# A trunk step of two layers: the norm factors applied behind the projections instead of ahead of them

### What is the reference?

```python
def _rmsnorm(x, g):
    xf = x.astype(jnp.float32)
    y = xf * lax.rsqrt(jnp.mean(xf * xf, axis=-1, keepdims=True) + NORM_EPS)
    return (y * g.astype(jnp.float32)).astype(x.dtype)

def _swiglu(h, w1, w3, w2):
    return (jax.nn.silu(h @ w1) * (h @ w3)) @ w2

for l in range(DEPTH):      # DEPTH = 2; sh, sc, g: shift, scale, gate from the conditioning
    h = _rmsnorm(x, W["norms"][l, 0]) * (1 + sc1) + sh1
    x = x + 0.5 * g1 * _swiglu(h, W["ffn_w1"][l, 0], W["ffn_w3"][l, 0], W["ffn_w2"][l, 0])
    h = _rmsnorm(x, W["norms"][l, 1]) * (1 + sc2) + sh2
    ...
    x = x + g2 * m.astype(x.dtype)           # m: mixer of h (attention and RWKV; then differential attention)
    h = _rmsnorm(x, W["norms"][l, 2]) * (1 + sc3) + sh3
    x = x + 0.5 * g3 * _swiglu(h, W["ffn_w1"][l, 1], W["ffn_w3"][l, 1], W["ffn_w2"][l, 1])
return _rmsnorm(x, W["final_norm"]), ...
```

### What was edited?

The operand of a sublayer's projection is `x` times the scale column of each feature, without the norm factor of the token. It is split into high and low parts tile by tile (`high`, `low`) in the stage ahead, as soon as a tile of `x` is updated. The 8 x 2 shift columns stand as columns 640 and 641 of the operand, so the second matmul of each pair in `up` and `in` slabs has 322 columns. The norm's sums are taken behind the first slab (`norm_sums`), the spreading behind the second (`norm_spread`), and a copy of the spread factors goes to SBUF (`spread_r`). Each `up` and `in` slab is then multiplied by these factors on its way out of PSUM by VectorE, and the shift is added: in `up` in SiLU's bias and in a VectorE operation, in `in` by ScalarE in place. The operand of `out` lies in another tile (`o_hi_t`, `o_lo_t`). The final norm works as before. Unused tables are dropped.

```diff
-        h_hi, h_hi_f = sb_two("h_hi", [P, DT, TOK], F32R, F32)
-        h_lo, h_lo_f = sb_two("h_lo", [P, DT, TOK], F32R, F32)
+        h_hi, h_hi_f = sb_two("h_hi", [P, DT, HT], F32R, F32)      # HT = TOK + 2
+        h_lo, h_lo_f = sb_two("h_lo", [P, DT, HT], F32R, F32)
...
-            return pp[(norm_at[k] + 2) % 4]
+            return pp[(norm_at[k] + (3 if k < NORMS - 1 else 2)) % 4]
...
-            sp.wait_ge(m_used, COLUMNWISE * DT + RING)
...
+            def high(k, t):                                         # ScalarE
+                if t == 0:
+                    nc.scalar.activation(h_hi[:, :, TOK:HT], mod[:, mod_at(l, 3 * s):mod_at(l, 3 * s) + DT, :], ACT.Copy).then_inc(n_shift, 1)
+                for a, b, g in SEGS:
+                    ins = nc.scalar.activation(h_hi[:, t, a:b], x[:, t, a:b], ACT.Copy, scale=mod[:, mod_at(l, 3 * s + 1) + t, g:g + 1])
+                ins.then_inc(n_hi, 1)
+            def norm(k):
+                root(k)
+                act.wait_ge(n_spread, k + 1)
+                nc.scalar.activation(spread_r[:, 0:LAT], norm_pair(k)[:, 0, :], ACT.Copy)
+                nc.scalar.activation(spread_r[:, LAT:TOK], norm_pair(k)[:, 1, 0:CTX], ACT.Copy).then_inc(n_copied, 1)
...
+                if i == 0:
+                    act.wait_ge(gate_acc, 2 * DT + 3)
+                    split_hi(0, n0)
+                    act.wait_ge(m_taken, COLUMNWISE * DT // 4 + 2)
+                    act.wait_ge(mod_fin, 1)
+                    for t in range(DT):
+                        high(0, t)
+                    split_hi(0, n0 + 1)
...
-                            nc.scalar.activation(silu_t, pp[(n0 + 2 * e) % 4][:, :, 0:HALF], ACT.Silu).then_inc(silu_done, 1)
+                            if first and e == 0:
+                                norm(norm_before[key])
+                                nc.scalar.preload_act_table(ACT.Silu)
+                            act.wait_ge(up_raw, 2 * i + (h0 + e + 1))
+                            for a, b2, g in SEGS:
+                                ins = nc.scalar.activation(silu_f[:, a:b2], silu_f[:, a:b2], ACT.Silu, bias=shifted[:, e, 0, g:g + 1])
+                            ins.then_inc(silu_done, 1)
...
                         if before_norm(i):                          # down and out
                             act.wait_ge(pair_free, n0 + j + 1 + RING)
+                            if norm_after(i) < NORMS - 1:
+                                high(norm_after(i), j)
...
+            def low(k, t):                                          # VectorE
+                ...
+                dve.wait_ge(n_hi, DT * k + t + 1)
+                for a, b, g in SEGS:
+                    ins = nc.vector.scalar_tensor_tensor(out=h_lo[:, t, a:b], in0=x[:, t, a:b],
+                                                         scalar=mod[:, mod_at(l, 3 * s + 1) + t, g:g + 1],
+                                                         in1=f32(h_hi[:, t, a:b]), op0=ALU.mult, op1=ALU.subtract)
+                ins.then_inc(n_lo, 1)
+            def scaled_slab(dst, ps, e, m, factor=1.0):
+                nc.vector.tensor_scalar(shifted[:, e, m, :], ps[:, 1, HALF:HALF + 2], factor, None, ALU.mult)
+                return nc.vector.tensor_tensor(dst, ps[:, :, 0:HALF], spread_t, ALU.mult)
...
-                            nc.vector.tensor_tensor(prod_t, silu_t, pp[(n0 + 2 * e + 1) % 4][:, :, 0:HALF],
-                                                    ALU.mult).then_inc(pair_free, 2)
+                            scaled_slab(silu_t, pp[(n0 + 2 * e) % 4], e, 0).then_inc(up_raw, 1)
+                            dve.wait_ge(slab_used, 4 * i + (n0 + 2 * e + 2 + RING))
+                            scaled_slab(prod_t, pp[(n0 + 2 * e + 1) % 4], e, 1).then_inc(pair_free, 2)
+                            ...
+                                ins = nc.vector.scalar_tensor_tensor(out=prod_f[:, a:b2], in0=prod_f[:, a:b2], scalar=shifted[:, e, 1, g:g + 1],
+                                                                     in1=silu_f[:, a:b2], op0=ALU.add, op1=ALU.mult)
...
+                        if before_norm(i) and norm_after(i) < NORMS - 1 and j:     # down and out
+                            low(norm_after(i), j - 1)
...
                     for w, v in ((hi, xh), (hi, xl), (lo, xh)):     # TensorE, slab()
                         for c in range(2):
-                            ins = nc.tensor.matmul(ps[:, c, 0:HALF], w, v[:, k, c * HALF:(c + 1) * HALF],
+                            n = HALF + (2 if c and shift else 0)
+                            ins = nc.tensor.matmul(ps[:, c, 0:n], w, v[:, k, c * HALF:c * HALF + n],
...
-                        two_slabs(n0, norm_before[key])
-                        slab(0, n0 + 2, kts, k0, xh, xl, None)
-                        slab(0, n0 + 3, kts, k0, xh, xl, None)
+                        slab(0, n0, kts, k0, xh, xl, tile_ready, (), shift)
+                        norm_sums(kk)
+                        slab(0, n0 + 1, kts, k0, xh, xl, None, (), shift)
+                        norm_spread(kk)
+                        slab(0, n0 + 2, kts, k0, xh, xl, None, (), shift)
+                        pe.wait_ge(n_copied, kk + 1)
+                        slab(0, n0 + 3, kts, k0, xh, xl, None, (), shift)
```

More of the change, by code:

```diff
@@ L129, in tables @@
     return base.astype(np.float32), attn.astype(np.float32), rwkv.astype(np.float32)
-BASE_W, ATTN_W, RWKV_W = 512, 2561, 1600
+BASE_W, ATTN_W, RWKV_W = 384, 1921, 1600
+HT = TOK + 2
 def build(nc, T):
@@ L163, in build @@
         eps = sb("eps", [P, 16])
-        small = sb("small", [P, 32])
+        small = sb("small", [P, 48])
+        spread_r = sb("spread_r", [P, TOK])
         pall = ctx.enter_context(nc.psum_tensor("banks", [P, 8, 512], F32))
         pp = [pall[:, 2 * i:2 * i + 2, :] for i in range(4)]
[L168 to L173, removed]
+        ident, mean_d, blk = (base[:, i * P:(i + 1) * P] for i in range(3))
+        cos, sin = attn[:, 0:512], attn[:, 512:1024]
+        band = attn[:, 1024:1920]
+        turn_sign = attn[:, 1920:1921]
         g_hi = hidden[:, 0:8, :]
@@ L176, in build @@
         mod_ring = work[:, 0:RING * DT * W].rearrange("p (s k w) -> p s k w", s=RING, k=DT)
-        silu_t = work[:, 4096:4736].rearrange("p (a b) -> p a b", a=2)
-        prod_t = work[:, 4736:5376].rearrange("p (a b) -> p a b", a=2)
+        silu_f, prod_f = work[:, 4096:4736], work[:, 4736:5376]
+        silu_t, prod_t, spread_t = (a.rearrange("p (a b) -> p a b", a=2) for a in (silu_f, prod_f, spread_r[:, :]))
         sq_acc = work[:, 5376:6016]
         sq_t = (work[:, 4096:4736], work[:, 4736:5376])
-        rt5 = work[:, 6016:6021]
+        rt5 = small[:, 40:45]
+        shifted = small[:, 32:40].rearrange("p (e m g) -> p e m g", e=2, m=2)
+        o_hi_t, o_lo_t = hidden[:, 8:16, :], hidden[:, 16:24, :]
         def col(i, n=1):
@@ L317, in sections_at, with loop_and_last @@
             return ([up] if j == min(b, 1) and up is not None else []) + ([own] if j == DT - 1 and own is not None else [])
[L319 to L323, removed]
+        def loop_and_last(eng, turns, turn, first):
+            if first:
+                turn(0, False, True)
+            with eng.Fori(1 if first else 0, turns - 1) as i:
+                turn(i, False, False)
+            turn(turns - 1, True, False)
         cols3 = cols[:, :].unsqueeze(2)
@@ L2165, in stage @@
                 ahead = LOOKAHEAD(i)
-                if key in norm_before:
-                    norm(norm_before[key])
-                if FRESH(i) and (kind, l % 2) != ("out", 1):
+                if i == 0:
[6 more added lines that the diff above has]
+                    split_hi(0, n0 + 1)
+                elif FRESH(i) and (kind, l % 2) != ("out", 1):
                     split_hi(0, n0)
@@ L2172, in stage, with turn @@
                     h0 = hid[key]
-                    nc.scalar.preload_act_table(ACT.Silu)
-                    def turn(i, last):
+                    if key not in norm_before:
+                        nc.scalar.preload_act_table(ACT.Silu)
+                    def turn(i, last, first):
                         for e in range(2):
@@ L2218, in stage @@
                             split_hi(0, n0 + j + 2)
[L2219 to L2222, removed]
+                        if j == 0:
+                            norm(norm_before[key])
+                        act.wait_ge(pair_free, n0 + j + 1 + RING)
+                        own = l % 2 or j < A_OWN
+                        for a, b2, g in SEGS:
+                            if own:
+                                dst = big[:, j if l % 2 else A_ORDER[j], a:b2]
+                            else:
+                                dst = praw[j % 2][:, 1:513] if g == 0 else praw[j % 2][:, 515:643]
+                            ins = nc.scalar.activation(dst, dst, ACT.Identity, bias=shifted[:, j % 2, 0, g:g + 1],
+                                                       scale=SCALE if l % 2 and j < CH else 1.0)
```

(79 more changed lines are left out.)

169 lines of the change are left out of this document (59 added, 110 removed).

### Where does the old version spend its time?

One profiled execution on the slowest core, in us unless ns is written; L12 is line 12 of the kernel. 1 busy time (PEld: TensorE's weight loads), 2 busy tenths in 40 slices (PEclk: granted clock), 3 DMA queues, 4 the chain that ended last, 5 costly groups with the idle time before them and its releaser, 6 DMA issues.

```text
span 3162.5 us, 65085 instructions
## 1 busy us (share of the span) xinstructions
PE 2965.2 (94%) x28421; PEld 2838.0 (90%) x28421; DVE 1594.0 (50%) x2398; ACT 928.4 (29%) x1579; POOL 0.2 (0%) x4
## 2 busy tenths in 40 slices
PE   7699999999789887999999999999999889999998
PEld 7699999998577767999999999999998669999997
DVE  3446464656655554555555655464543765232324
ACT  1221212324543332321212321212322763212222
POOL 0000000000000000000000000000000000000000
PEclk6799999999788898999999999999999989999998
DMA  6244444331000003244444344444342002222221
GB/s 214 78 116 129 124 132 112 95 88 32 4 5 5 6 5 87 81 131 116 113 134 120 87 121 126 119 127 124 98 120 65 19 14 67 80 72 75 73 73 60
DMA packets 396627, 272.79 MB, mean 86 GB/s; under 512 B 13547, under 2 KB 374150, under 8 KB 396294
## 3 DMA queue, kind: packets, MB, share of 16 engines
q1 hardware_dynamic: 396422, 269.77, 30.4%
HBM read 257.67 MB, written 4.06 MB: 83 GB/s over the span
## 4 chain that ended last, share of the span: by engine, by line
PE 87%; DVE 7%; ACT 3%; issue 2%; DMA 1%; SPq 0%; ACTq 0%; DVEq 0%
PE banks L2556 68%; PE banks L2580 2%; PE banks L2511 2%; PE banks L1722 2%; PE banks L887 1%; PE banks L2587 1%; PE banks L1774 1%; PE banks L881 1%; PE banks L870 1%; DVE h_lo_as_f L1467 1%; DVE big L2354 1%; PE banks L769 1%; DMA raw<-ffn_w 1%; PE banks L2566 1%; PE banks L956 1%
## 5 line engine op out<-in xcount | busy, mean ns | idle before, releaser
L2556 PE MATMUL banks<-h_hi,w_hi 128*128 128x320 f32 x3600 | 821.9, 309 | 11.4 <-DVE w_lo L2253 10.9
L2556 PE MATMUL banks<-h_hi,w_lo 128*128 128x320 f32 x3600 | 820.9, 309 | 0.0
L2556 PE MATMUL banks<-h_lo,w_hi 128*128 128x320 f32 x3600 | 820.5, 309 | 0.0
L2556 PEld LDWEIGHTS banks<-h_hi,w_hi 128*128 128x128 f32 x3600 | 602.4, 188 | 12.3 <-issue 11.7
L2556 PEld LDWEIGHTS banks<-h_lo,w_hi 128*128 128x128 f32 x3600 | 602.5, 188 | 0.0
L2556 PEld LDWEIGHTS banks<-h_hi,w_lo 128*128 128x128 f32 x3600 | 602.1, 188 | 0.0
L2556 PE MATMUL banks<-big_as_f32r,w_hi 128*128 128x320 f32 x2816 | 529.1, 309 | 4.5 <-DVE w_lo L2253 3.5
L2253 DVE TENSOR_TENSOR w_lo<-raw,w_hi 128x1024 fp32r<-128x1024 f32 x333 | 399.3, 1219 | 214.8 <-ACT w_hi L2130 214.1
L2130 ACT ACTIVATE w_hi<-raw 128x1024 fp32r<-128x1024 f32 x333 | 341.4, 1049 | 442.4 <-DMA raw<-ffn_w 287.2
L2556 PEld LDWEIGHTS banks<-big_as_f32r,w_hi 128*128 128x128 f32 x2816 | 441.5, 188 | 6.3 <-DVE w_lo L2253 4.3
L2398 DVE TENSOR_TENSOR work<-work,banks 128x640 f32<-128x640 f32 x88 | 72.3, 821 | 612.2 <-PE banks L2556 597.1
(11 more groups left out here) (333 smaller groups left out, 2598.4 us busy)
## 6 DMA issues: line engine op xcount, KB each, us to landing
raw<-ffn_w SPq DMA_DIRECT2D x272, 512.0 KB, 5.1
work<-mod_w SPq DMA_DIRECT2D x136, 512.0 KB, 3.7
raw<-w_in_c SPq DMA_DIRECT2D x24, 512.0 KB, 3.8
raw<-w_in_ab SPq DMA_DIRECT2D x21, 512.0 KB, 4.1
w_hi_as_f<-mod_w SPq DMA_DIRECT2D x8, 512.0 KB, 4.7
raw<-w_out_ab SPq DMA_DIRECT2D x8, 512.0 KB, 5.2
work<-big SPq DMA_DIRECT2D x64, 64.0 KB, 2.6
raw<-w_out_c SPq DMA_DIRECT2D x8, 512.0 KB, 5.6
```

Source lines behind the costliest of these rows:

```text
L2556: ins = nc.tensor.matmul(ps[:, c, 0:HALF], w, v[:, k, c * HALF:(c + 1) * HALF], start=(k == 0 and w is hi and v is xh), stop=(k == kts - 1 ...
```

### How fast was the old version?

| | |
|---|---|
| time, median of 3 | 3151.97 us (3149.65 to 3170.47) |
| the profiled execution, its own time | 3164.28 us |
| its span in the trace | 3162.5 us, mean granted TensorE clock 0.948 |
| TensorE (PE) busy | 2965.2 us, 94% |
| VectorE (DVE) busy | 1594.0 us, 50% |
| ScalarE (ACT) busy | 928.4 us, 29% |
| chain of work that ended last | PE 87%, DVE 7%, ACT 3%, issue 2% |

### What did the forecast say?

The prediction took the kernel to be bound by TensorE where the change acts, its chain of waits broken only at the norms. 37 + 15 - 5 - 3 = 44 us took 3151.97 to about 3108 us, 8 times in 10 between 3088 and 3135.

### Faster or slower?

The edit saved 1.0% of the run time.

The kernel after takes 3125.54 us, the median of 6 runs (3116.05 to 3138.13); the kernel before takes 3154.01 us over 6 runs. The ratio is 0.9899, with a 95% interval of 0.9875 to 0.9924. The profiled execution took 3132.38 us, with a span of 3130.6 us against 3162.5.

The account below looks back on a forecast made before the run.

Parts of the forecast that it names:

- Five norms: At each of five norms a 24.93 us gap becomes 17.5, 7.4 us less, part of it clock; 37 us gained in all.
- Norm 0: The stretch from 88.31 to 136.17, 47.9 us, was estimated to fall to 33 us, so 15 less.
- a slab wholly at half clock: At norm 0 the first slab may run at half clock; the stretch was estimated at 33 us.
- Two more columns: 322 columns in half the matmuls of 221 `up` and `in` slabs, 24 x 0.9 ns each, cost TensorE about 5 us.
- the strongest way to slower: 642-column tiles and 322-column matmuls over 2% slower, or every pair about 0.8 us late from VectorE; either costs over 60 us.
- VectorE's added work: About 2 us more per pair of slabs; longer `in` tails into attention and some later `down` starts cost 3 us in all.
- The stated ways to slower: Matmuls over 2% slower, or VectorE making every pair late; either gives about 3175 us; slower by over 1%: chance 0.07.

### Why was the prediction right in its direction and range, and off in its terms?

The forecast was 3108 us, between 3088 and 3135, faster by over 1% with a chance of 0.74. Measured were 3125.54 us and a ratio of 0.9899 (0.9875 to 0.9924). The direction and the range held, and the gain is clear of noise, though not that it is over 1%; it was 28 us by the medians and 32 by the spans, not 44. That the time lies inside the range is in part luck: both gains and both costs were put too low, and the errors cancel for the most part. The main cause of the gain is the one that was argued: the norm's chain of sums, root, reciprocal and spreading no longer stops TensorE. With sums and spreading put back ahead of the first slab, and root and reciprocal first in their queues, while operands stay split beforehand and factors stay behind the products, none of the gain was left in the time: 3165.37 us, ratio 1.0017 (0.9999 to 1.0036). Over five norms the stretch from the last slab to the end of the next stage was then 709.4 us, against 709.2 before and 674.5 after. What that kernel still gains at norm 0, it loses for the most part to slower slabs and later `down` stages. Outside the mixers (the attention and RWKV parts, whose time varies from run to run) its span was 3.6 us below that of the kernel before, where the kernel after is 32.5 below.

- **Five norms, 37 us forecast, 44.0 measured** (34.7 net of the slower slabs). The forecast counted the sums and the spreading at the durations that they had in the gap, 0.88 and 2.51 us. Between slabs they take 0.77 and 1.11 us, at a granted clock of 1.00, and five times these 1.5 us are about the 7 us that were missed. The part that makes operands ready in time is small: with the chain back in the path, the kernel lost 34.9 of the 44.0.
- **Norm 0, 15 us forecast, 21.5 measured** (19.9 net). The mechanism held: the low parts start when the gates are in, and the third slab begins at 113.69 us in place of 136.17. The two slabs with sums and spreading were put at 33 us and took 26.6 (87.14 to 113.69). The first slab took 8.86 us at a granted clock of 0.81; a slab wholly at half clock had been feared. Where the sums stand matters little here: with sums, root, reciprocal and spreading put ahead, the stretch to the end of the `up` stage took 127.4 us against 126.5 (146.4 before).
- **Two more columns, 5 us forecast, 22.1 measured: the term that was mis-sized.** It took the streaming of two columns, 0.9 ns a matmul, and left the operand tiles' new step of 642 columns only to the strongest way to slower (slabs over 2% slower, for over 60 us). The price there was wrong as well: 2% of 221 slabs of 7.04 us are 31 us, not over 60. A steady slab went from 7.040 to 7.140 us. With 322 columns alone in the kernel before, tiles 640 wide, it took 7.120 and the kernel was slower by a factor of 1.0064 (1.0043 to 1.0084). With tiles of 642 and 320 columns it took 7.093, with tiles of 656 and 322 columns 7.093 too. So both parts cost, the columns nearly four times what was forecast. The Trainium skill, TensorE: Matmul & The Clock Gate, section "Back-to-back issue gap", writes the spacing of isolated matmuls as N/2.4 + 2.5 ns. By that, an estimate, two columns are 0.8 ns. The slabs here, where each matmul has a weight load and follows at once, disagree: they lose 3.3 ns for each matmul of 322 columns.
- **VectorE's added work, 3 us forecast, about 12 measured.** That it keeps up in `in` was right (90.90 of 152 us busy). What the longer tails into the mixers cost is not shown: the first mixer was 3.8 us longer and the second 3.2 shorter, and the two together vary from 639 to 654 us between runs. What was under-sized is the `down` stages that start later: the three behind blocks with late weights took 148.4 us in place of 136.1. The chain on VectorE and ScalarE from the landing of the weights to the last operand tile is 6.95 us long at one of them in place of 4.7, which makes 6.7 us over the three. The weights also land later, 4.4 us over the three: their loads are issued 0.9 us later against the end of the block, and two of them take longer. The remaining 1.3 us are TensorE's low clock behind the third, 0.82 granted in place of 1.00. Scaling the product before splitting the weights didn't help there (3141.69 us, ratio 0.9933); both stand on the same engines, in series.
- **Not foreseen:** the smaller table at the start lands 2.4 us sooner, and the first modulation columns are done 1.2 us sooner; no run isolates this.

The two gains were under-sized by 13.5 us and the two costs by 26.4; with the 1.2 us of the start that is 44 + 13.5 + 1.2 - 26.4 = 32.3. The stated ways to slower didn't happen: the slabs were slower by 1.4%, not by over 2%, and in steady state TensorE doesn't wait for VectorE (152.17 of 152.20 us busy in the first `in` stage).

### What carries over to other kernels?

A chain of tiny steps across engines between two dense stretches cost its own length and then the clock behind it; a factor that is the same for a whole column of the product can go behind the product, and the chain under the first slabs, where it is nearly free. What is attached to the operand for this is paid in every matmul: measure one slab with the new shape and the new step before counting it as columns over rate. Where an epilogue grows by steps that wait for each other on two engines, look at the handovers where something is late already, not at the busy share.

### What did the runs show of the hardware?

- The spacing of 320-column fp32r matmuls with a weight load each is 146.7 ns at a step of 640 columns (2560 bytes) from tile to tile, the same at every position of a slab within 1 ns; with operand tiles whose step is not a multiple of 256 bytes (642 or 656 columns) it varies from 140 to 159 ns by position. The pattern repeats from slab to slab, and with 656 columns every four tiles.
- In the kernel before with 322 columns in the first matmul of each pair, the 320-column matmuls slowed down as well: the next one started 148.4 ns behind them on average, and 148.1 ns behind those of 322 columns.
- Ten 128-column fp32 matmuls took 2.50 us at a granted clock of 0.50 and 1.11 us at 1.00, a factor of 2.3.
